# First key selection of a product-key expert layer moved into its query projection; residual fetch and first gate split rescheduled

## The diff under test

The score matmuls, the copies of the scores and the first selection, which ran after the projection for all heads, become a task of each head that starts when its projection is done, during WQ. The selection's operations are the same, in groups of four with a step between them. In D, the sums of candidates and the products of the look-up are one operation over eight heads instead of eight. `HELP` grows from 13 to 22 odd units. In UP the residual is read in four pieces of 512 KB at units 190, 205, 220 and 235 instead of three transfers at unit 80. The first gate splits (`split(2)`) stand three units earlier.

```diff
-HELP = range(U["D"] + 5, U["D"] + 30)
+HELP = range(U["D"] + 1, U["D"] + 44)
...
 # SyncE
-                if n == U["UP"] + 80:
-                    e.wait_ge(s_asl, 32)
+                if n == U["UP"] + 190:
+                    e.wait_ge(s_asl, 43)
                     e.wait_ge(s_hd, 32)
-                    e.dma_start(H5[0], kept[TS:TS + 128, :]).then_inc(s_h5, 16)
                     e.dma_start(H5[1][0:TS, :], kept[0:TS, :]).then_inc(s_h5, 16)
+                if n == U["UP"] + 205:
                     e.dma_start(H5[1][TS:128, :], kept[TS + 128:256, :]).then_inc(s_h5, 16)
+                if n in (U["UP"] + 220, U["UP"] + 235):
+                    r = slice(1024, 2048) if n == U["UP"] + 235 else slice(0, 1024)
+                    e.dma_start(H5[0][:, r], kept[TS:TS + 128, r]).then_inc(s_h5, 16)
...
 # ScalarE
+            def query(hd):
+                yield
+                yield
+                e.wait_ge(s_sp, hd + 1)
+                cp(SCS[:, :, hd * 256:(hd + 1) * 256], B[4 + hd % 4].rearrange("p (t w) -> p t w", t=2)).then_inc(s_sc, 1)
...
-            for i in range(8):
-                e.wait_ge(s_sp, i + 1)
-                cp(SCS[i // 4][:, hcol(i % 4)], B[(i + 4) % 8]).then_inc(s_sc, 1)
...
-                if u == U["UP"] - 1:
+                if u == U["UP"] - 4:
                     split(2)
...
 # VectorE
+            def query(hd):
+                yield
+                yield
+                yield
+                chain()
+                e.wait_ge(s_sc, hd + 1)
+                yield from top16([(SCS[:, t, (2 * hd + c) * 128:(2 * hd + c + 1) * 128], ts4[:, t, 2 * hd + c, :],
+                                   tu4[:, t, 2 * hd + c, :]) for t in range(2) for c in range(2)], 1)
+
+            fm_tiles(U["WQ"], 16, tasks, unit, lambda i, u: tasks.add(query(i // 2)))
...
                 for t in range(2):
-                    sc3 = SCS[t].rearrange("p (i k) -> p i k", k=128)
-                    for i in range(0, 16, 4):
-                        chain()
-                        e.wait_ge(s_sc, 8)
-                        top16([(sc3[:, j, :], ts3[:, j, :], tu3[:, j, :]) for j in range(i, i + 4)])
-                        yield
-                        yield
...
-                    for hd in range(8):
-                        ca = CA[:, hd * 256:(hd + 1) * 256].rearrange("p (a b) -> p a b", b=16)
-                        counted(tt(ca, bc(ts3[:, 2 * hd, :], 16), bm(ts3[:, 2 * hd + 1, :], 16), ALU.add))
+                    counted(tt(ca4, s4[:, :, 0, :].unsqueeze(3).to_broadcast(four),
+                               s4[:, :, 1, :].unsqueeze(2).to_broadcast(four), ALU.add))
...
-                        for hd in range(8):
-                            o = tmp[:, hd * 256:(hd + 1) * 256].rearrange("p (k a) -> p k a", a=16)
-                            counted(tt(o, o, bm(ti3[:, hd, c, :], 16), ALU.mult))
+                        counted(tt(o4, o4, ti3[:, :, c, :].unsqueeze(2).to_broadcast(four), ALU.mult))
...
-                e.wait_ge(s_h5, 48)
+                e.wait_ge(s_h5, 16)
...
 # TensorE
+            def query(hd):
+                yield
+                e.wait_ge(s_sk, 16)
+                e.wait_ge(s_q, hd + 1)
+                if hd >= 4:
+                    e.wait_ge(s_sc, hd - 3)
+                for t in range(2):
+                    for c in range(2):
+                        i = 2 * hd + c
+                        last = mm(B[4 + hd % 4][:, (2 * t + c) * 128:(2 * t + c + 1) * 128],
+                                  QT[:, i, t * 128:(t + 1) * 128], SK[:, i * 128:(i + 1) * 128])
+                last.then_inc(s_sp, 1)
...
-            for n in range(8):
-                t, c = n // 4, n % 4
-                for i in range(4 * c, 4 * c + 4):
-                    last = mm(B[(n + 4) % 8][:, (i % 4) * 128:(i % 4) * 128 + 128], QT[:, i, t * 128:(t + 1) * 128],
-                              SK[:, i * 128:(i + 1) * 128])
-                last.then_inc(s_sp, 1)
```

More of the change, by code:

```diff
@@ L19 @@
 TS, ND = 64, 192
+SCRATCH = 8320
+PICKED, PICK0, PICK1 = 160, 64, 60
 END = object()
@@ L330, in build @@
             GR = AGf[0:64, 10240:12288]
-            carve = carver(AGf[:, 128 * ND - 7808:128 * ND])
-            SCS = [carve(2048), carve(2048)]
+            carve = carver(AGf[:, 128 * ND - SCRATCH:128 * ND])
+            SCSf = carve(4096)
+            SCS = SCSf.rearrange("p (t w) -> p t w", t=2)
             CA = carve(2048)
-            TS_, TI = carve(256), carve(256)
-            TIU = carve(256).bitcast(U32)
+            TS_, TI = carve(512), carve(256)
+            TIU = carve(512).bitcast(U32)
             BS = carve(128)
@@ L1033, in sink_q @@
                 cp(QT[:, i:i + 2, :], B[i // 2 % 4].rearrange("p (a t) -> p a t", a=2)).then_inc(s_q, 1)
+                tasks.add(query(i // 2))
             fm_tiles(U["WQ"], 16, tasks, unit, sink_q)
-            for i in range(8):
-                e.wait_ge(s_sp, i + 1)
-                cp(SCS[i // 4][:, hcol(i % 4)], B[(i + 4) % 8]).then_inc(s_sc, 1)
             exper = Experts()
             def topk():
+                for _ in range(5):
+                    yield
                 for t in range(2):
-                    for _ in range(14):
+                    for _ in range(11):
                         yield
-                    e.wait_ge(k_v, 165 * t + 130)
+                    e.wait_ge(k_v, PICKED + PICK0 * t + 43)
                     act(PK[:, 256:384], PK[:, 256:384], ACT.Exp).then_inc(k_a, 1)
@@ L1064, in onehots @@
                     ins.then_inc(s_oi, 1)
-                e.wait_ge(k_v, 326)
+                e.wait_ge(k_v, PICKED + PICK0 + PICK1)
                 e.wait_ge(s_k, 6)
@@ L1102, in gelu @@
                 if tc < ND:
-                    assert (i + 2) * ND <= 128 * ND - 7808
+                    assert (i + 2) * ND <= 128 * ND - SCRATCH
                     e.wait_ge(s_sp, 8)
@@ L1645, in _ @@
             norm(4)
[L1646 to L1651, removed]
             kn = [0]
@@ L1661, in counted, with top16 @@
                 kn[0] += 1
-            def top16(items):
-                n0 = kn[0]
+            def top16(items, rest):
+                n0, m = kn[0], len(items)
                 for j, (v, b, p) in enumerate(items):
@@ L1669, in top16 @@
                     counted(e.max_index(p[:, 0:8], b[:, 0:8], v))
+                for _ in range(rest):
+                    yield
                 for j, (v, b, p) in enumerate(items):
-                    e.wait_ge(k_v, n0 + j + 5)
+                    e.wait_ge(k_v, n0 + m + j + 1)
                     counted(e.match_replace(v, b[:, 0:8], v, -3.0e38))
                 for j, (v, b, p) in enumerate(items):
-                    e.wait_ge(k_v, n0 + j + 9)
+                    e.wait_ge(k_v, n0 + 2 * m + j + 1)
                     counted(e.max(b[:, 8:16], v))
+                for _ in range(rest):
+                    yield
                 for j, (v, b, p) in enumerate(items):
-                    e.wait_ge(k_v, n0 + j + 13)
+                    e.wait_ge(k_v, n0 + 3 * m + j + 1)
                     counted(e.max_index(p[:, 8:16], b[:, 8:16], v))
+            ts4 = TS_.rearrange("p (t i k) -> p t i k", t=2, k=16)
+            tu4 = TIU.rearrange("p (t i k) -> p t i k", t=2, k=16)
+            def query(hd):
+                yield
+                yield
+                yield
+                chain()
[3 more added lines that the diff above has]
+            fm_tiles(U["WQ"], 16, tasks, unit, lambda i, u: tasks.add(query(i // 2)))
+            e.wait_ge(s_hd, 32)
+            e.wait_ge(s_gr, 16)
+            e.wait_ge(n_a, 30)
+            stt(HS[0:TS, :], h[0:TS, 0, :], small[0:TS, 12:13], GR, ALU.mult, ALU.mult).then_inc(s_hs, 1)
+            exper = Experts()
             def topk():
-                ts3 = TS_.rearrange("p (i k) -> p i k", k=16)
-                tu3 = TIU.rearrange("p (i k) -> p i k", k=16)
                 ti3 = TI.rearrange("p (h c k) -> p h c k", c=2, k=16)
@@ L1686, in topk @@
                 g3 = gg.rearrange("p (h k) -> p h k", k=16)
-                tmp = SCS[0]
-                for t in range(2):
-                    sc3 = SCS[t].rearrange("p (i k) -> p i k", k=128)
-                    for i in range(0, 16, 4):
-                        chain()
-                        e.wait_ge(s_sc, 8)
-                        top16([(sc3[:, j, :], ts3[:, j, :], tu3[:, j, :]) for j in range(i, i + 4)])
-                        yield
-                        yield
-                    chain()
-                    counted(e.tensor_copy(TI, TIU))
-                    chain()
-                    for hd in range(8):
-                        ca = CA[:, hd * 256:(hd + 1) * 256].rearrange("p (a b) -> p a b", b=16)
-                        counted(tt(ca, bc(ts3[:, 2 * hd, :], 16), bm(ts3[:, 2 * hd + 1, :], 16), ALU.add))
-                        if hd % 4 == 3:
-                            yield
+                ca4 = CA.rearrange("p (h a b) -> p h a b", a=16, b=16)
```

(46 more changed lines are left out.)

## What the kernel has to compute

```python
def peer_ffn(hn, w_query, sub_keys, expert_down, expert_up):
    q = (xt @ w_query).reshape(t, PEER_HEADS, 2, PEER_HALF)            # 8 heads, 2 halves of 128
    scores = jnp.einsum('thcd,hckd->thck', q, sub_keys)                # 128 keys for each half
    top_s, top_i = lax.top_k(scores, PEER_TOPK)                        # first selection: 16 of 128
    cand_s = (top_s[:, :, 0, :, None] + top_s[:, :, 1, None, :]).reshape(t, PEER_HEADS, 256)
    cand_i = (top_i[:, :, 0, :, None] * 128 + top_i[:, :, 1, None, :]).reshape(t, PEER_HEADS, 256)
    best_s, best_pos = lax.top_k(cand_s, PEER_TOPK)                    # second selection: 16 of 256
    expert_idx = jnp.take_along_axis(cand_i, best_pos, axis=-1)
    gates = jax.nn.softmax(best_s, axis=-1)
    # per token: out = sum over picks of gate * gelu(expert_down[idx] . x) * expert_up[idx]
...
h = h + peer_ffn(hn, ...)
```

## Where the time went without the edit

| | before |
|---|---|
| median of 3 runs | 3277.46 us (3272.35 to 3289.13) |
| the profiled execution: time, span | 3267.55 us, 3265.8 us |
| granted TensorE clock, mean | 0.983 |
| TensorE matmul busy | 3108.8 us (95%) |
| VectorE busy | 2222.7 us (68%) |
| ScalarE busy | 1658.6 us (51%) |
| GpSimd busy | 398.7 us (12%) |
| chain that ended last | PE 69%, DMA 15%, DVE 10%, ACT 3%, issue 2% |

### One profiled run, no edit

How to read it: one execution, slowest core, us unless ns; L and a number is a source line. 1 busy time by engine, 2 the same in 40 slices (tenths; PEclk the granted TensorE clock), 3 DMA queues, 4 the chain that set the end, 5 groups by cost and what they waited for, 6 DMA issues and landing times.

```text
span 3265.8 us, 47808 instructions
## 1 busy us (share of the span) xinstructions
PE 3108.8 (95%) x19650; PEld 2840.4 (87%) x19650; DVE 2222.7 (68%) x3337; ACT 1658.6 (51%) x2490; POOL 398.7 (12%) x262
## 2 busy tenths in 40 slices
PE   7999999999999998899999997799999999899999
PEld 6999989999998887799897896799999977677777
DVE  4465566555555444656555559989988878788887
ACT  5444445444444435544444444499955544454444
POOL 1000000000000000000000013123222223233231
PEclk9999999999999999999999999899999999999999
DMA  5643354555555664564344655588899989999997
GB/s 186 187 159 117 125 168 157 184 182 186 182 183 190 194 194 151 156 188 155 116 134 144 200 186 166 172 274 289 289 327 344 335 306 342 341 367 363 365 345 265
DMA packets 189435, 727.76 MB, mean 223 GB/s; under 512 B 21121, under 2 KB 21249, under 8 KB 179873
## 3 DMA queue, kind: packets, MB, share of 16 engines
q1 hardware_dynamic: 160688, 585.44, 53.6%
q0 software_dynamic: 28160, 137.51, 12.0%
q10 hardware_dynamic: 368, 1.75, 0.2%
HBM read 719.24 MB, written 4.19 MB: 222 GB/s over the span
## 4 chain that ended last, share of the span: by engine, by line
PE 69%; DMA 15%; DVE 10%; ACT 3%; issue 2%; SPq 0%; ACTq 0%; DVEq 0%
PE b L1902 69%; DMA hsb<-in_dnr,ex 8%; DMA raw<-in_up 5%; DVE wlo L1156 3%; DMA aaf<-in_up,ex 2%; DVE aaf L1153 2%; DVE ar L1145 1%; ACT whi L576 1%; DVE hsb L1805 1%; PE b L1910 1%; DMA raw<-in_dn 0%; DVE ar L1672 0%; DVE ar L1669 0%; DVE ar L1678 0%; ACT aa L572 0%
## 5 line engine op out<-in xcount | busy, mean ns | idle before, releaser
L1156 DVE TENSOR_TENSOR wlo<-raw,whi 128x1024 fp32r<-128x1024 f32 x1091 | 1327.2, 1226 | 698.2 <-ACT whi L576 695.8
L1902 PE MATMUL b<-aa,whi 128*128 128x256 f32 (+1 forms) x7744 | 1643.7, 306 | 39.2 <-DVE wlo L1156 37.3
L576 ACT ACTIVATE whi<-raw 128x1024 fp32r<-128x1024 f32 x1104 | 1154.6, 1055 | 806.7 <-DMA raw<-in_up 322.6
L1902 PEld LDWEIGHTS b<-aa,whi 128*128 128x128 f32 x7744 | 1275.7, 192 | 49.5 <-DVE wlo L1156 25.6
L1902 PE MATMUL b<-aa,wlo 128*128 128x256 f32 (+1 forms) x4896 | 1306.0, 271 | 0.0
L1902 PEld LDWEIGHTS b<-aa,wlo 128*128 128x128 f32 x4896 | 942.0, 193 | 0.0
L1902 PE MATMUL b<-whi,asb 128*128 128x512 f32 x1536 | 521.4, 394 | 37.1 <-DVE wlo L1156 30.4
L1902 PE MATMUL b<-wlo,asb 128*128 128x512 f32 x1024 | 400.3, 391 | 0.0
L1902 PEld LDWEIGHTS b<-whi,asb 128*128 128x128 f32 x1536 | 289.8, 189 | 114.6 <-issue 54.6
L1902 PE MATMUL b<-whi,aa 128*128 128x512 f32 x1152 | 367.0, 397 | 10.8 <-DVE aa L1156 7.3
L576 ACT ACTIVATE ar<-b 128x512 f32<-128x512 f32 (+2 forms) x149 | 82.7, 559 | 416.3 <-PE b L1902 402.6
(11 more groups left out here) (160 smaller groups left out, 2098.4 us busy)
## 6 DMA issues: line engine op xcount, KB each, us to landing
raw<-in_dn SPq DMA_DIRECT2D x256, 512.0 KB
raw<-in_up SPq DMA_DIRECT2D x256, 512.0 KB
raw<-in_wgu SPq DMA_DIRECT2D x176, 512.0 KB
raw<-in_wdn SPq DMA_DIRECT2D x88, 512.0 KB
raw<-in_w1fm SPq DMA_DIRECT2D x74, 512.0 KB
raw<-in_w2fm SPq DMA_DIRECT2D x74, 512.0 KB
raw<-in_wo SPq DMA_DIRECT2D x64, 512.0 KB
raw<-in_w1v SPq DMA_DIRECT2D x32, 512.0 KB
```

What stands on the lines that cost most here:

```text
L576: return e.activation(o, i, ACT.Copy)
L1156: return e.tensor_tensor(o, a, high.bitcast(F32), ALU.subtract)
L1902: return e.matmul(o, l, r, start=start, stop=stop)
```

## A guess before measuring

VectorE was taken to limit D's first stretch, with TensorE and then transfers bounding what follows. The sum: 40 from D, minus 3 in WQ, plus 5 and 4 in UP, about 45 us, so 3233 us, range 3208 to 3256.

## Measured

Run time went down by 1.4%.

| | before | after |
|---|---|---|
| median | 3274.9 us (4 runs, 3271.98 to 3289.13) | 3233.58 us (4 runs, 3226.32 to 3237.79) |
| ratio | | 0.9863, 95% interval 0.9827 to 0.9899 |
| span of the profiled execution | 3265.8 us | 3236.0 us |
| granted TensorE clock, mean | 0.983 | 0.987 |
| TensorE, VectorE busy | 3108.8, 2222.7 us | 3101.0, 2218.8 us |

The kernel became 41 us faster by the medians, and 29.8 us by the two profiled executions. VectorE's busy time has hardly changed: the work went elsewhere in time, not away.

What follows compares the result with a forecast made beforehand.

Steps and rivals of the forecast that it cites:

- D's first 60 units are bound by VectorE, and taking the selection out pays: Start of D, about 1930 to 2130 us: VectorE never rests, about 60 us lost; the change gains about 40.
- Some 65 of VectorE's 200 us leave the stretch, which makes it level with TensorE near 140: D's first stretch: selection about 45 us, most of 23.3 us of small operations, and nine splits leave VectorE.
- The selection's last head: End of WQ: the last head's selection was to spill over into D.
- The selection fits into the query projection at 2 to 4 us of stalls: WQ: a head needs about 5.7 us, with 7 free in its four units; fits barely, 2 to 4 us of stalls.
- the delay of the splits that the forecast feared most: WQ: selection lumps delay splits beyond three units of lead; with GpSimd's delays, time near 3295 us; slower: 0.04.
- A D unit takes 2.16 us at full pace: D: one unit of 16 matmuls costs 2.16 us at the pace of 222 matmuls in 30 us.
- Once the two engines are level, 10 to 15 us of stalls stay: D's first stretch: VectorE and TensorE level, work in lumps, so 10 to 15 us of stalls stay.
- Nine more splits on GpSimd take about 12 us off VectorE: D's first stretch: nine more splits, of about 1.3 us each, leave VectorE for GpSimd.
- 48 narrow operations become six wide ones at two thirds of the cost: D's first stretch: 48 small products and sums cost 23.3 us; two thirds kept as six wide operations.
- Spreading the residual gives 4 us: UP: shortens one transfer wait of 18.77 us, neighbours about 8, but the bytes still pass: 3 to 5 us.
- The earlier gate splits give 5 us: UP: earlier gate splits take most of a wait of 6.2 us, counted as 5.

## Afterwards

### Why the forecast came true, and where its terms did not

The main cause is the move of the first selection out of D's first stretch, where VectorE is the limit: with that alone the kernel took 3242.96 us against 3269.76 (ratio 0.9915), and everything else without it gave 3262.11 (ratio 0.9968). The stretch is measured from the fetch of D's unit 6 to that of unit 66. The forecast was 3233 us, 45 below the kernel before; 3233.58 was measured, at a ratio whose interval allows 33 to 57 us. Point by point:

- *D's first 60 units are bound by VectorE, and taking the selection out pays.* Right. The time for units 6 to 66 fell from 202.8 to 169.1 us, 33.7 where about 40 was forecast. With the move alone it was 173.8. TensorE's waits there fell from 45.4 to 20.2 us. The other 8.4 are its own busy time, 157.4 to 149.0 us, while its mean granted clock rose from 0.93 to 0.97; by the ratio of the clocks some 6.5 of them are the clock's (an estimate from these numbers). The forecast had no such term.
- *Some 65 of VectorE's 200 us leave the stretch, which makes it level with TensorE near 140.* Wrong: its busy time fell from 196.4 to 160.8 us, by 35.6; 34.3 with the move alone, 7.6 with everything but the move. The selection's last head stayed, as forecast (24 of its 160 operations, 6.7 us), but was not taken off the 45 us; the help of GpSimd freed next to nothing, and the wide operations little (both below). VectorE is still the limit, busy 160.8 of 169.1 us.
- *The selection fits into the query projection at 2 to 4 us of stalls.* Right, and on the safe side: TensorE waits for nothing there, VectorE is busy 14.00 us of 20 (7.36 before), and the delay of the splits that the forecast feared most did not come; from the projection's first fetch to D's sixth 1.8 us are won rather than 3 lost. The projection ends 5.4 us later (D's first fetch after the projection's first), because the score matmuls now lie in it, and D's first units are shorter by what they took.
- *A D unit takes 2.16 us at full pace.* Wrong. The stretch with 222 matmuls in 30 us also has the gates' matmuls, and ten units of it take 27.2 us. Ten units that nothing holds up take 22.8 us, 2.28 each, so the floor for the 60 units is 137 us; the time was 66 us above it before, and is 32 above it now. The score matmuls, which the forecast counted into its loss, ran ahead of the stretch (1921.4 to 1928.8 us).
- *Once the two engines are level, 10 to 15 us of stalls stay.* Too low: TensorE waits 20.2 us, and with its other work there (transposes, the gates' first matmuls) and a clock below 1.00 the stretch stays 32 us above the floor. Some 15 of them lie in the last ten of the 60 units, 38.0 us where 22.8 is the floor, and those ten took 38.0 to 40.6 in all seven kernels. There TensorE waits 4.6 to 6.1 us at once for the last reduction of the look-up, which its own transposes need; no part of the change touches that.
- *Nine more splits on GpSimd take about 12 us off VectorE.* The term that failed most. With 13 units instead of 22 the stretch was 172.3 us, with none 172.6, with 22 169.1 and, in the kernel that differs in UP alone, 170.0. VectorE's busy time in it was 160.2, 161.7, 160.8 and 160.7. A VectorE split that meets one of GpSimd's takes 2.74 us on average in the changed kernel (12 of 40; those that meet none take 1.2), so what was handed over came back as delay. The kernel with no help at all measured a ratio of 0.9868, within the noise of the whole change.
- *48 narrow operations become six wide ones at two thirds of the cost.* The size was right, 23.3 to 15.4 us of VectorE, but the stretch shows little of it: from the move alone (173.8) to the kernel with the wide operations and the same 13 units on GpSimd (172.3) are 1.5 us. Splits at 1441 ns on average in place of 1353, 48 of them, take about 4 back, and VectorE's busy time in the stretch fell by only 1.9 us, from 162.1 to 160.2. What became of the rest was not tried.
- *Spreading the residual gives 4 us.* Nearly right. Units 80 to 90 of UP take 24.9 us on average in the four kernels with four pieces and 35.3 in the three with three transfers, but units 190 to 240 take 130.0 against 122.4. So 10.4 are won and 7.6 handed back, since the same bytes now pass there: about 3 net.
- *The earlier gate splits give 5 us.* Wrong. The wait of 6.2 us went, and one of 5.4 us for the sum of D's last tiles stood in its place. Units 0 to 10 of UP take 27.4 to 31.3 us in the four kernels with early splits and 29.3 to 32.5 in the three with late ones: 1.4 us on average, no more than the scatter.

So the sum was right although its terms were not: stretch and projection together gave 35.5 us for 37 forecast, but nearly all of it from one part of the change, and UP gave 2.9 for 9. That the stretch came out near its forecast is in part luck: 65 us were to leave VectorE, cut to a gain of 40 by TensorE's pace and some stalls; 35.6 left it, and 33.7 of them reached the time, because VectorE stayed the limit. The profiled pair shows 29.8 us, the medians 41; 5.5 us of the difference are what the changed kernel's profiled execution lost late in D, which the four other kernels with the move did not, and the rest is within the runs' spread.

### What to carry to other kernels

Work of an engine that is the limit in one stage and idle in the stage before is worth moving if its inputs come piece by piece: here the move took 34 us off VectorE where it was the limit, which won 29 there, and the work cost nothing where it went. Count what really leaves: the last piece of the moved work stayed behind. Before handing elementwise work to GpSimd, compare the mean of one VectorE operation with and without its company: the row of the group shows it at once. A wait that ends last is worth only its distance to the next one; read what else ends at the same place before counting it.

### What was not expected of the hardware

A VectorE subtraction of two 128x1024 tiles in SBUF takes 1.21 us alone. Of the twelve in the changed kernel that met a GpSimd subtraction of other tiles ten took 2.2 to 4.4 us, and two 1.21: one of these began 0.17 us ahead of GpSimd's, the other 0.12 us before its end (GpSimd's takes 2.4 us at its shortest, up to 4.4). It is not a slowing in proportion. The Trainium skill says so ("SBUF — State Buffer", section "Who interferes with whom"): a VectorE instruction with two SBUF inputs and a GpSimd one that reads SBUF exclude one another, and the later one waits for the other's end. The trace agrees: by the profile the split of 3.40 us that began at 1981.55 ended at 1984.95, which is 1.08 us after the end of a GpSimd split at 1983.87 and so about its own 1.21 us of work after it.

Operations with one SBUF input are not all spared. The searches keep their time in this stretch (in 256 elements 413 ns in the changed kernel and 417 without GpSimd's splits). But the changed kernel's cast of 128x256 that met a GpSimd split took 1.83 us, where the one that met none took 0.29, and a cast of 64x128 that met one took 2.30 us, where it takes 0.22 in the kernel without GpSimd's splits:

```profile
L1725 DVE CAST ar<-ar x2: 294/1062/1831, 1946.4 to 2012.6; 128x256 f32<-128x256 uint32 x2
L1775 DVE CAST aaf<-aaf x1: 2299/2299/2299, 2009.4 to 2009.4; 64x128 uint32<-64x128 f32 x1
```
